# Stick-breaking attention: the first piece of a head's weights formed between the exponential and the logarithm of the next head

**Profile.** The page is one execution under the profiler, slowest core; times in us unless marked ns, Lnnn a source line. Parts: engine busy times, 40 slices in busy tenths (PEclk is TensorE's granted clock), DMA queues, the critical chain, the costliest instruction groups (busy, mean ns, idle before and its releaser), DMA issues.

```text
span 1976.4 us, 24087 instructions
## 1 busy us (share of the span) xinstructions
PE 1945.8 (98%) x9444; PEld 1562.6 (79%) x9444; DVE 1110.3 (56%) x1351; ACT 661.9 (33%) x742; POOL 150.5 (8%) x101
## 2 busy tenths in 40 slices
PE   6999999999989999999999999999999999999999
PEld 5788888876577888888888888888778788888887
DVE  4865564589888565633666533246569774333222
ACT  3422222242254322222432222234248743222211
POOL 0100000121411000001100000111022020000000
PEclk9999999999989999999999999999999999999999
DMA  9454544436413545432354522323245323222232
GB/s 394 170 206 176 206 165 166 158 106 180 126 55 138 208 174 194 175 124 93 116 213 170 191 93 79 102 100 124 95 99 137 107 86 107 85 106 85 88 98 90
DMA packets 50777, 275.88 MB, mean 140 GB/s; under 512 B 7456, under 2 KB 8096, under 8 KB 25760
## 3 DMA queue, kind: packets, MB, share of 16 engines
q1 hardware_dynamic: 47648, 270.87, 39.0%
q10 hardware_dynamic: 3072, 4.23, 0.9%
HBM read 251.94 MB, written 2.10 MB: 129 GB/s over the span
## 4 chain that ended last, share of the span: by engine, by line
PE 89%; DVE 4%; ACT 2%; issue 1%; DMA 0%; ACTq 0%; DVEq 0%; SPq 0%
PE ps L1491 27%; PE ps L1493 26%; PE ps L1492 26%; PE ps L1734 2%; PE ps L1512 1%; PE ps L1837 1%; PE ps L1853 1%; PE ps L1823 1%; PE ps L1619 1%; PE ps L1519 1%; DVE w L896 0%; PE ps L1532 0%; PE ps L1537 0%; PE ps L1531 0%; ACT h_hi L676 0%
## 5 line engine op out<-in xcount | busy, mean ns | idle before, releaser
L1491 PE MATMUL ps<-h_hi,w 128*128 128x512 f32 x1552 | 610.5, 393 | 1.2 <-DVE h_lo L995 1.0
L1493 PE MATMUL ps<-h_hi,w 128*128 128x512 f32 x1552 | 605.0, 390 | 0.0
L1492 PE MATMUL ps<-h_lo,w 128*128 128x512 f32 x1552 | 604.8, 390 | 0.0
L1491 PEld LDWEIGHTS ps<-h_hi,w 128*128 128x128 f32 x1552 | 291.7, 188 | 74.2 <-issue 12.8
L1493 PEld LDWEIGHTS ps<-h_hi,w 128*128 128x128 f32 x1552 | 291.5, 188 | 61.2
L1492 PEld LDWEIGHTS ps<-h_lo,w 128*128 128x128 f32 x1552 | 291.8, 188 | 58.8
L896 DVE TENSOR_TENSOR w<-raw,w 128x1408 fp32r<-128x1408 f32 (+1 forms) x104 | 201.0, 1933 | 204.4 <-ACT w L630 204.4
L630 ACT ACTIVATE w<-raw 128x1408 fp32r<-128x1408 f32 (+1 forms) x104 | 164.7, 1583 | 418.0 <-PE ps L1493 405.8
L1491 PE MATMUL ps<-g_hi,w 128*128 128x512 f32 x704 | 274.5, 390 | 0.0
L1493 PE MATMUL ps<-g_hi,w 128*128 128x512 f32 x704 | 274.2, 389 | 0.0
L1492 PE MATMUL ps<-g_lo,w 128*128 128x512 f32 x704 | 274.2, 389 | 0.0
(11 more groups left out here) (217 smaller groups left out, 1710.8 us busy)
## 6 DMA issues: line engine op xcount, KB each, us to landing
raw<-up_d SPq DMA_DIRECT2D x88, 1024.0 KB, 6.4
ada_raw<-ada_d SPq DMA_DIRECT2D x64, 1024.0 KB, 4.8
raw<-down_d SPq DMA_DIRECT2D x64, 704.0 KB, 4.1
raw<-mix_d SPq DMA_DIRECT2D x28, 1024.0 KB, 4.8
stage<-ada_d SPq DMA_DIRECT2D x12, 1024.0 KB, 20.1
stk<-parted SPq DMA_DIRECT2D x32, 256.0 KB, 4.0
stk<-parted SPq DMA_DIRECT2D x32, 128.0 KB, 2.3
u_blk<-u SPq DMA_DIRECT2D x48, 64.5 KB, 2.0
```

Source lines behind the costliest of these rows:

```text
L1491: pe.matmul(dst, a_hi_, b_hi_, start=start, stop=False, skip_group_check=True)
L1492: pe.matmul(dst, a_hi_, b_lo_, start=False, stop=False, skip_group_check=True)
L1493: return pe.matmul(dst, a_lo_, b_hi_, start=False, stop=stop, skip_group_check=True)
```

**Starting point.**

- time, median of 3 runs: 1976.34 us (1975.79 to 1976.45)
- time of the profiled execution: 1978.21 us
- its span in the profile: 1976.4 us
- PE busy: 1945.8 us, 98%
- DVE busy: 1110.3 us, 56%
- ACT busy: 661.9 us, 33%
- POOL busy: 150.5 us, 8%
- first and last start of the weights' exponentials: 1476.9 and 1566.2 us

**Reference program.**

```python
z = jnp.einsum('bhqd,bhkd->bhqk', qb, kf)
mask = (key_pos[None, :] < t[:, None])[None, None]
neg_log_keep = jnp.where(mask, jax.nn.softplus(z), 0.0)
rcs = lax.cumsum(neg_log_keep, axis=3, reverse=True)
suffix = jnp.concatenate([rcs[..., 1:], jnp.zeros_like(rcs[..., :1])], axis=-1)
a = jnp.where(mask, jnp.exp(jax.nn.log_sigmoid(z) - suffix), 0.0)
return jnp.einsum('bhqk,bhkd->bhqd', a, vf)
```

**Modification.** The weights of piece 0 of head t - 1 stand between ScalarE's exponential and its logarithm of piece 0 of head t, and no longer behind the logarithm. Piece 1 keeps its place.

```diff
                     act.activation(w, w, ACT.Exp, scale=-1.0).then_inc(ln_step, 1)
+                    if t >= 1 and p == 0:
+                        weights(t - 1, 0)
                     act.wait_ge(ln_step, 5 * t + 2 * p + 2)
                     act.activation(w, w, ACT.Ln, bias=ones[:, 0:1]).then_inc(ln_step, 1)
                     if t == 0 and p == 1:
                         v_copy(11, 3)
-                    if t >= 1:
-                        weights(t - 1, p)
+                    if t >= 1 and p == 1:
+                        weights(t - 1, 1)
```

**Estimate beforehand.** The prediction took the ring of dependences through PE, ACT and DVE as the bound, with no engine having room. A logarithm 0.58 us later in six even heads, 6 x 0.58 = 3.5 us, gave 1979.8 us, range 1977.4 to 1981.9 us.

**Effect.** Run time stayed within half a per cent, up by 0.17%.

| | before | after |
|---|---|---|
| time, median of 21 runs each | 1976.34 us | 1979.39 us |
| lowest to highest | 1975.22 to 1977.07 us | 1978.58 to 1980.92 us |
| time of the profiled execution | 1978.21 us | 1979.79 us |
| its span | 1976.4 us | 1978.0 us |

The ratio is 1.0017, with a 95% interval of 1.001 to 1.0023: the change costs 3.05 us, and the interval leaves 2.0 to 4.5 us.

What follows compares the result with a forecast made beforehand.

Steps and rivals of the forecast that it cites:

- the earlier logits: PE, even heads: the next logits no longer wait 0.34 us for the weights, but PE meets the later low part behind them.
- the ring: Sixteen-head attention pipeline: dependences through PE, ACT and DVE, logits back to logits, set the time; logarithm on it, weights not.
- a pair's term: Even heads 4 to 14: the later logarithm moves softplus by 0.58 us, lost six times, 3.5 us.
- the whole shift of the logarithm: ACT, even heads: the logarithm ends at 1509.41 instead of 1508.83, moving DVE's softplus by 0.58 us.
- What odd heads do: Odd heads: the logarithm comes later too, but DVE is busy until then with other work; nothing more is lost.
- PE's 0.34 us of waiting for the weights: PE, before the next logits in even heads: this gap of 0.34 us only moves.
- the low part: Low part of DVE's split, awaited by PE's suffix matmul of 1511.51; it moves later with softplus, by 0.58 us.
- the other side: Even heads: if the later logarithm is absorbed, the 0.34 us gap closes six times, 2 us less, 1974.3 us; no separate chance.
- the even heads 4 to 14: Attention pipeline: the heads where the ring passes six times, each losing 0.58 us, 3.5 us in all.

**Why the prediction was right, and which of its terms were off.**

The prediction gave 1979.8 us, and 1979.39 were measured.

**The cause.** Moving the weights' first piece in front of the next head's logarithm makes that logarithm end about 0.57 us later, and in every even head next to nothing hides this: the chain from logits (PE) over magnitude, exponential and logarithm (ACT), softplus and split (DVE) and suffix sums (PE) back to logits closes with less than 0.1 us of slack. DVE shows it directly: before, it goes from one instruction to the next with at most 0.05 us between them through the first five pairs of heads, and after, it stands idle for some 0.4 us in each of these pairs, in front of the softplus of the even head, until the logarithm ends. With the new order in the even heads alone the kernel took 1979.73 us, all of the loss; with it in the odd heads alone 1976.30 us, the time of the kernel before. A pair of heads takes 12.185 us instead of 11.683, six times: 3.0 us of the 3.05 measured.

**That the delay of the logarithm costs, not the weights' reads or the earlier logits.** The prediction put the logarithm on the ring and the weights off it, from the rows. With the old order and five small copies in front of the even heads' logarithm, which delayed it by 0.34 us, the kernel took 1.69 us more, 6 x 0.27 us being 1.6. The copies made the weights later too, but all that DVE waited for in the first four pairs was the logarithm (0.16 to 0.18 us a pair).

**The size of a pair's term.** The prediction took the whole shift of the logarithm, 0.58 us, as lost, and 6 x 0.58 = 3.5 us. The shift was sized well (in the trace the logarithm starts 0.60 us after the exponential and not 0.03: 0.57 us), but the loss is 0.50 on average. DVE's softplus had started at 1508.91 in the kernel before, as soon as the magnitude of piece 1 left DVE (its 0.68 us began at 1508.32), and not because of the logarithm, which had ended at 1508.83. So there was some slack between the logarithm and its reader, of 0.08 us at most, and the prediction counted none. After the change the softplus starts 0.03 us behind the logarithm, with 0.41 us of idle time ended by it.

The six pairs bear this out. The first five, in which DVE has no pause before the change, take 11.70 us each on average, and lose 0.45 to 0.52 us. In the sixth, where no more queries are split, DVE has idle time even before the change (timeline of the kernel before, DVE's magnitude of piece 1 in head 14):

```profile
1554.89 0.69 DVE L1421 TENSOR_SCALAR sp_abs<-ps 128x512 uint32<-128x512 uint32 x1 [0.99 <-PE ps L1823]
```

That pair takes 11.62 us before, and it loses 0.57 us, the whole shift. With the small copies in its place the same holds: of a delay of 0.34 us the first five pairs lose 0.23 to 0.30 us and the sixth 0.33. So in five pairs DVE's own work, and not the ring, was the longest before, by 0.08 us; after the change the ring is the longest in all six, at 12.18 or 12.19 us.

**What odd heads do.** The prediction said that their logarithm comes later too but is hidden by DVE's work. With the new order in the odd heads alone, the logarithm of head 7 ended 0.03 us before the softplus began, DVE had no idle time in between, and a pair took 11.67 us on average of six.

**What the earlier logits bring.** PE's 0.34 us of waiting for the weights was said to move, not to vanish. In the trace after, the logits have no idle time and the suffix sums behind them have 0.61 us for the high part and, on the weight load, 0.23 us for the low part; the prediction had named the low part alone. What it got wrong is the price of the other side: it said that closing this gap six times would give 2 us if the later logarithm were absorbed. The gap was worth nothing. With the magnitudes of even heads left out in the old order it was gone, and the first five pairs took 11.69 us instead of 11.70.

**What was left out: the first pairs.** The prediction counted the even heads 4 to 14 and gave head 2 no loss, without a reason. In the profile before, this place could not show one: PE came late there, because the granted clock had fallen (to 0.62 on average, as shown below). Where it stayed full, the stretch from head 1's magnitude to the first product with the values takes 15.39 and 15.42 us in two executions with the old order in head 2, and 15.75 and 15.74 in two with the new, so head 2 costs 0.35 us more. Its weights wait 0.69 us for suffix sums while the logarithm stands behind them, and then DVE waits for the logarithm. Timeline of the kernel after (L850 is the weights, L875 the logarithm, L1430 the softplus):

```profile
1482.41 0.81 ACT L850 ACTIVATE a_f<-ps 128x768 f32<-128x768 f32 x1 [0.69 <-PE ps L1839]
...
1483.12 0.93 ACT L875 ACTIVATE sp_abs<-sp_abs,ones 128x768 f32<-128x768 f32 x1
...
1484.08 0.96 DVE L1430 SCALAR_TENSOR_TENSOR sp_abs<-ps,sp_abs 128x768 f32<-128x768 f32 x1 [0.28 <-ACT sp_abs L875]
```

The mended sum is 6 x 0.50 + 0.35 = 3.35 us. The prediction's 3.5 us had one term too large by 0.5 us and lacked one of 0.35, which nearly cancel; that the sum came so close is in part luck. 3.05 us were measured, and the last 0.3 us lie well inside the interval of 2.0 to 4.5 us.

**What to carry to other kernels.**

In a pipeline where three engines pass work round a ring, an instruction with a late reader should not go in front of one whose reader is due at once, even if it is ready and even if another engine waits for it: the gap it closed on PE (0.34 us here) had cost nothing, and a longer one opened behind the logits. Before such a move, ask for both instructions which engine reads the result next, and whether that engine was still busy when the result came; the same move cost 0.50 us beside even heads and nothing beside odd ones. And check what the moved instruction itself waits for, since everything behind it on its engine now waits for that too.

**What the runs showed of the hardware.**

Back-to-back instructions on ScalarE overlap by about 0.09 us in these traces if the second does not read the first's result, and follow after 0.03 us if it does. The weights start at 1506.80 and the exponential ends at 1506.89; the logarithm, which reads the exponential's result, starts 0.03 us behind it in the old order (1507.89 after 1507.86). The five copies of one column, 0.19 us each (the median of the 30 is 187 ns), take 0.56 us together. The Trainium skill, "ScalarE: Activation LUTs", under "What ACT_TABLE_LOAD costs", gives 93 ns for the overlap of instructions back to back; the traces agree where the second does not read the first's result, and not where it does. So 0.8 us of weights delay the logarithm by only 0.57 us, and five copies of 0.19 us by only 0.34.

DVE's cast of the first piece takes 1.30 us in the odd heads of the first five pairs, where GpSimd's additions run beside it (cast from 1503.72, additions from 1501.96 to 1504.59), and 0.56 us in all other heads from head 4 on, where none run. No run took the additions away, so their part in it is not shown; but before the change DVE is what bounds these pairs, and 0.74 us of each go there.

The granted clock of PE differs between executions at the same place. At the start of the heads PE is idle for some 2 us, waiting for the first split of head 1. In the profiled execution before, the clock then fell for a few microseconds; in that of after, with the same wait, it did not. Windows views (stretch, its length, then PE, PEld, DVE, ACT and POOL busy, and behind them the granted clock, 1.00 being 2.4 GHz and 0.50 being 1.2 GHz), before:

```profile
1478.00:1481.20 3.20, 1.14 (x9) 0.93 (x8) 3.13 (x5) 2.23 (x4) 2.62 (x2) 1.00 0.52 121
1482.50:1487.00 4.50, 4.50 (x22) 4.12 (x20) 3.35 (x6) 3.46 (x5) 0.00 (x0) 0.62 0.87 203
```

and after:

```profile
1478.00:1481.20 3.20, 1.11 (x8) 0.86 (x7) 3.13 (x4) 2.87 (x5) 2.00 (x2) 1.00 0.72 165
1482.50:1487.00 4.50, 4.04 (x24) 3.44 (x24) 4.15 (x6) 4.44 (x7) 0.00 (x0) 1.00 0.72 174
```

PE was busy for 1.14 and 1.11 us of the first stretch; only one of the two saw its clock fall behind it, to 0.62 on average. It is no mark of the order: of the other five profiled executions, that of the new order in odd heads shows 0.62 there too, that of the new order with the magnitudes left out 0.78, and those of the old order with the small copies, of the old order with the magnitudes left out and of the new order in even heads show 1.00. Where it fell to 0.62 in the old order, the stretch from head 1's magnitude to the first product with the values took 16.51 us, against 15.40 at full clock: 1.1 us. The two profiled executions with the 0.62 also lie 1.9 and 1.3 us over the medians of their kernels, while that with the 0.78 lies 0.35 us over, so this drop can be a part, not all, of the spread between executions. The Trainium skill, "TensorE: Matmul & The Clock Gate", under "What's actually happening", says of the clock's rise at a kernel's start that its point varies from run to run, since the chip's measuring does not reset when the kernel starts. These traces show the like for a fall in the middle of a kernel, in three of seven executions; whether it has the same cause no run here shows. For the reading of two traces it means that the spans (1976.4 and 1978.0 us) differ by 1.6 us where the medians differ by 3.05: the length of a pair, taken six times inside one trace, was the steadier measure.
